# Two of the four late modulation parts weighed and added up on VectorE, in place of sums of every strip on TensorE

## The diff under test

Parts f = 1 and f = 2 are no longer summed unit by unit on TensorE. VectorE multiplies each of their units, all 128 x 1024 elements, by the conditioning value of its partition, once for the context and once for the latents, and adds it to two accumulators (`weigh`). When eight units are in, TensorE sums each accumulator over its partitions, in one round of four strips for the context and one for the latents (`weighed_sums`), with columns of ones that are zero elsewhere. The units of f = 1 now stream in the keys, where VectorE weighs them at the places that `WEIGHED` names. Those of f = 2 are weighed in z, one to a round, and 7 taps of the convolution stand in each round in place of 13; what is left of the taps comes later. The four units of f = 3 that stood in z are summed after round 4. The diff leaves out the new tile, the semaphores and the setting of `first_cols`.

```diff
@@ -77,9 +77,9 @@
     m = lambda n: [("MB", 0, k) for _, k in zip(range(n), mb)]
     items = [("K01", 0)] + m(2) + [("K", 1, 0), ("Q", 0)] + m(1) + [("Q", 1), ("SC", 0)] + m(3) + [("K", 1, 1)]
     for h in range(2, H):
-        items += m(1) + [("K", h, 0), ("SC", h - 1), ("Q", h), ("K", h, 1)]
-
-    items += [("RG", 0), ("RG", 1), ("MS",)] + [("RG", i) for i in range(2, NBANK)] + [("SC", H - 1), ("MC",), ("SK",)]
+        items += m(1) + [("K", h, 0)] + ([("WS",)] if h == H - 1 else []) + [("SC", h - 1), ("Q", h), ("K", h, 1)]
+
+    items += [("WC",), ("RG", 0), ("RG", 1), ("MS",)] + [("RG", i) for i in range(2, NBANK)] + [("SC", H - 1), ("MC",), ("SK",)]
     assert next(mb, None) is None
     return items
 
@@ -90,10 +90,18 @@
 GAP_SUMS = [("MB", MF - 1, k) for k in range(KB // 2, KB)]
 
 
+MOD_SEQ = {1: 0, 0: 1, 2: 2, 3: 3}
+WEIGHED_AT = {("MB", f, k): KB * x + k for x, f in enumerate((1, 2)) for k in range(KB)}
+
+WEIGHED = {("Q", 0): [0], ("SC", 0): [1], ("K", 1, 1): [2], ("K", 2, 0): [3, 4, 5], ("SC", 1): [6], ("K", 2, 1): [7]}
+LATE_SUMS = {4: [("MB", MF - 1, k) for k in range(KB // 2)]}
+
+
 def stream_units():
 
     units = []
     for it in EARLY:
+        units += [("MB", 1, k) for k in WEIGHED.get(it, ()) if it[0] != "K"]
         if it[0] == "K01":
             units += [("K", 0, 0)] + PAIRS[0] + [("K", 0, 1)] + [u for pair in PAIRS[1:] for u in pair] + [("K", 1, 0)]
         elif it[0] == "Q":
@@ -104,10 +112,12 @@
             units += [("RG", 2 * it[1]), ("RG", 2 * it[1] + 1)]
         elif it[0] in ("K", "MB") and it not in units:
             units.append(it)
+        units += [("MB", 1, k) for k in WEIGHED.get(it, ()) if it[0] == "K"]
     units += [("RG", n) for n in range(2 * NBANK, 16)]
     for j in range(KB):
         units += [("U", j), ("U", j + KB)]
-    units += [("MB", f, k) for f in range(1, MF) for k in range(KB) if ("MB", f, k) not in GAP_SUMS]
+    for k in range(KB):
+        units += [("MB", 2, k)] + LATE_SUMS.get(k, [])
     units += [("SV", e) for e in range(4)]
     for h in range(H):
         for x in (0, 1):
@@ -128,7 +138,7 @@
 OF_CORE = ("SK", "SV")
 SHARED = [u for u in UNITS if u[0] not in OF_CORE]
 MINE = [u for u in UNITS if u[0] in OF_CORE]
-SUMMED = [u for u in UNITS if u[0] == "MB"]
+SUMMED = [u for u in UNITS if u[0] == "MB" and u not in WEIGHED_AT]
 SUMMED_AT = {u: n for n, u in enumerate(SUMMED)}
 
 NM2 = 4
...
@@ -317,7 +328,10 @@
         dist, dmask, dback = rg_.put("dist", [4, DC]), rg_.put("dmask", [DC]), rg_.put("dback", [DC])
         ident = at("ident", [P], G + 16 * DC)
         rg_ = Region(G, GSIZE)
-        rgs, bgs = rg_.put("rgs", [16, OWN]), rg_.put("bgs", [16, OWN])
+        rgs = rg_.put("rgs", [16, OWN])
+        macc = at("macc", [2, KB, P], rg_.off)
+        bgs = rg_.put("bgs", [16, OWN])
+        assert 2 * KB * P <= 16 * OWN
         sg, sr = rg_.put("sg", [2, WIN]), rg_.put("sr", [2, 2, OWN])
         rsum_off = rg_.off
         rinv_off = room(T * 4)
...
@@ -384,7 +399,9 @@
         LAST = DONE["K", H - 1, 1]
         V_DONE = USED["V", H - 1, 3]
 
-        mod_bank = lambda f: 7 if f == 2 else 6
+        mod_bank = lambda f: {1: 7, 2: 5}.get(f, 6)
+        turned_at = lambda f: ps[:, mod_bank(f) if f else 7, 16 * (f == 1):16 * (f == 1) + 16]
+        weighed_into = lambda f, w: p32[:, :, H - 2 + w, :] if f == 1 else macc[:, w, :, :]
 
         def summed(f):
 
@@ -409,6 +426,8 @@
                             sp.wait_ge(pe_pair, old[1] % KB + 1)
                         elif old in SPLIT_AT:
                             sp.wait_ge(w_lo, SPLIT_AT[old] + 1)
+                        elif old in WEIGHED_AT:
+                            sp.wait_ge(macc_ok, 2 * WEIGHED_AT[old] + 2)
                         elif old in SUMMED_AT:
                             sp.wait_ge(pe_sums, SUMMED_AT[old] + 1)
                         else:
...
@@ -715,28 +735,48 @@
                     hi, lo = parts(u)
                     dve.tensor_tensor(lo[:, :, :], slot(u)[:, :, :], hi[:, :, :].bitcast(F32), ALU.subtract).then_inc(w_lo, 1)
 
+                def weigh(f, k):
+
+                    u = ("MB", f, k)
+                    loaded(dve, u)
+                    if (f, k) == (1, 0):
+                        dve.wait_ge(pe_split, DONE["K", 0, 1])
+                    for w in (0, 1):
+                        c, into = cond[:, w, k:k + 1], weighed_into(f, w)
+                        if k == 0:
+                            mm = dve.tensor_scalar(into, slot(u)[:, :, :], c, None, ALU.mult)
+                        else:
+                            dve.wait_ge(macc_ok, 2 * WEIGHED_AT[u] - 1 + w)
+                            mm = dve.scalar_tensor_tensor(into, slot(u)[:, :, :], c, into, ALU.mult, ALU.add)
+                        mm.then_inc(macc_ok, 1)
+
                 def mod_rows(f):
 
-                    dve.wait_ge(pe_sums, summed(f))
+                    if f in (1, 2):
+                        dve.wait_ge(macc_sums, f)
+                    else:
+                        dve.wait_ge(pe_sums, summed(f))
                     dve.tensor_copy(flat(rows[:, :, :]), ps[:, mod_bank(f), 0:2 * P]).then_inc(mrow_ok, 1)
 
                 def mod_part(f):
 
                     b = MG + KB * f
                     by_half = lambda t_: t_.rearrange("p (j x) -> p x j", x=2)
-                    turned = ps[:, mod_bank(f) if f else 7, 0:16].rearrange("p (x j w) -> p x j w", x=2, w=2)
-                    dve.wait_ge(mc_full, f + 1)
+                    turned = turned_at(f).rearrange("p (x j w) -> p x j w", x=2, w=2)
+                    dve.wait_ge(mc_full, MOD_SEQ[f] + 1)
                     for w in (0, 1):
                         mo = dve.tensor_tensor(by_half(mod[:, b:b + KB, w]), turned[:, :, :, w], by_half(v(V_BM + b, KB)), ALU.add)
                     mo.then_inc(mod_ok, 1)
                     if b == M_SC2:
-                        dve.wait_ge(mod_ok, f + 1)
+                        dve.wait_ge(mod_ok, MOD_SEQ[f] + 1)
                         for w in (0, 1):
                             mo = dve.scalar_tensor_tensor(scale2[:, :, w], mod[:, b:b + KB, w], 1.0, v(V_N2), ALU.add, ALU.mult)
                         mo.then_inc(mod_ok, 1)
 
 
-                dve.wait_ge(init_ok, 5)
+                dve.wait_ge(init_ok, 6)
+                for w in (0, 1):
+                    dve.tensor_copy(first_cols[:, w, w:w + 1], ones[:, 0:1]).then_inc(cols_ok, 1)
                 dve.wait_ge(cond_sig, 1)
                 dve.tensor_tensor(flat(cond[:, :, :]), v(V_CC, 2 * KB), cond_s[:, :], ALU.mult).then_inc(cond_ok, 1)
                 dve.wait_ge(cond_ok, 1)
@@ -900,6 +940,9 @@
                 for it in EARLY:
                     for u in AHEAD.get(it, ()):
                         low(SPLIT_AT[u])
+                    if it[0] != "SC":
+                        for k in WEIGHED.get(it, ()):
+                            weigh(1, k)
                     if it[0] == "K01":
                         dve.wait_ge(rrow_ok, G3)
                         norm_k(0, 0)
@@ -922,11 +965,17 @@
                         weigh_scores(it[1])
                         if it[1] + 1 < H:
                             norm_k(it[1] + 1, 0)
+                            for k in WEIGHED.get(it, ()):
+                                weigh(1, k)
                             decay_mask(it[1] + 1)
                             rotate_k0(it[1] + 1)
                     elif it[0] == "K" and it[2] == 1:
                         norm_k(it[1], 1)
                         rotate_k1(it[1])
+                    elif it[0] == "WS":
+                        mod_rows(1)
+                    elif it[0] == "WC":
+                        mod_part(1)
                     elif it[0] == "MS":
                         mod_rows(0)
                 mod_part(0)
@@ -1019,18 +1068,17 @@
                                              scale1[:, k, 1:2], zt[:, :].rearrange("p (h n) -> p h n", h=H),
                                              ALU.mult, ALU.add).then_inc(z_ok, 1)
                     if k < KB - 1:
-                        conv_taps(13)
-                    if k in (2, 5):
-                        mod_rows(k // 3 + 1)
-                    if k in (3, 6):
-                        mod_part(k // 3)
+                        weigh(2, k)
+                        conv_taps(7)
 
                 for d in (0, 1):
                     for h in range(H):
                         dve.wait_ge(eq_ok, H * d + h + 1)
                         dve.tensor_tensor(qs[:, d, 2 * h:2 * h + 2, :], q[:, 2 * h:2 * h + 2, OC:], each(eq[:, d, h, :], 2),
                                           ALU.mult).then_inc(qs_ok, 1)
+                weigh(2, KB - 1)
                 conv_taps(63)
+                mod_rows(2)
 
                 def center_y(h):
                     dve.wait_ge(mu_full, h + 1)
@@ -1049,9 +1097,11 @@
                     dve.tensor_tensor(yh, yh, rgs[:, 4 * h:4 * h + 4, :], ALU.mult).then_inc(yg_ok, 1)
 
```

(53 more changed lines are left out.)

## The computation

```python
cond = silu(c_ctx), silu(c)                  # one vector of 1024 for the context, one for the latents
mod = cond @ w_mod + b_mod                   # 6 parts of 1024
sh1, sc1, g1, sh2, sc2, g2 = split(mod, 6)
h = rmsnorm(x, norm1_g) * (1 + sc1) + sh1
u, q, k, v, rg, bg = split(h @ w_in)         # u -> GLU -> depthwise conv of width 31 -> A
                                             # q, k, v -> retention in two directions -> B
x = x + g1 * ((sigmoid(ga) * A + sigmoid(gb) * B) @ w_out)
h2 = rmsnorm(x, norm2_g) * (1 + sc2) + sh2
x = x + g2 * (relu(h2 @ w_mlp1) ** 2 @ w_mlp2)
```

## The kernel as it stood

| what | us |
| --- | --- |
| time before, median of 3 runs | 602.15 |
| lowest and highest of them | 601.18, 602.75 |
| the profiled execution's own time | 601.06 |
| its span on the slowest core | 599.2 |
| TensorE matmul busy in the span | 579.9 |
| VectorE busy in the span | 342.9 |
| ScalarE busy in the span | 165.1 |
| GpSimd busy in the span | 61.5 |

### One profiled run, no edit

One profiled execution on the slowest core, in us unless ns is written; L12 is line 12 of the kernel. 1 busy time (PEld: TensorE's weight loads), 2 busy tenths in 40 slices (PEclk: granted clock), 3 DMA queues, 4 the chain that ended last, 5 costly groups with the idle time before them and its releaser, 6 DMA issues.

```text
span 599.2 us, 10411 instructions; the slowest of 8 cores (597.8 to 599.2 us)
## 1 busy us (share of the span) xinstructions
PE 579.9 (97%) x4386; PEld 550.2 (92%) x4386; DVE 342.9 (57%) x726; ACT 165.1 (28%) x268; POOL 61.5 (10%) x44
## 2 busy tenths in 40 slices
PE   4799999999999999999999999999999999999996
PEld 3587999999999999977789999999998999999996
DVE  4477887557365959977789743600124212276774
ACT  4565513131203430000020123810001111165651
POOL 0000221212104600000000714000000000000000
PEclk9799999999999999999999999999999999999999
DMA  8999955232139998845646899999998998899931
GB/s 233 327 327 330 306 182 188 71 107 70 41 134 292 294 337 285 235 122 206 247 147 205 254 278 311 313 273 273 257 276 254 281 289 275 265 265 341 295 136 40
DMA packets 37919, 140.21 MB, mean 234 GB/s; under 512 B 4208, under 2 KB 4336, under 8 KB 37616
## 3 DMA queue, kind: packets, MB, share of 16 engines
q1 hardware_dynamic: 37872, 139.54, 74.9%
HBM read 138.41 MB, written 1.11 MB: 233 GB/s over the span
## 4 chain that ended last, share of the span: by engine, by line
PE 95%; DMA 2%; DVE 1%; issue 0%; ACT 0%; SPq 0%; DVEq 0%
PE ps L1271 46%; PE ps L1263 13%; PE ps L1389 8%; PE ps L1503 8%; PE ps L1230 3%; PE ps L1505 3%; PE ps L1189 2%; PE ps L1352 2%; PE ps L1418 2%; PE ps L1312 2%; DMA ring<-w_shared 2%; PE ps L1168 1%; PE ps L1245 1%; PE ps L1176 1%; PE ps L1384 0%
## 5 line engine op out<-in xcount | busy, mean ns | idle before, releaser
L1271 PE MATMUL ps<-hown,ring 128*128 128x144 f32 (+1 forms) x896 | 118.1, 293 | 0.0
L1271 PEld LDWEIGHTS ps<-hown,ring 128*128 128x128 f32 x896 | 116.8, 190 | 0.4 <-ACT q L583 0.4
L971 DVE SCALAR_TENSOR_TENSOR conv<-glu,vec,conv 128x192 f32<-128x192 f32 x240 | 81.7, 416 | 0.0
L1271 PEld LDWEIGHTS ps<-h,ring 128*128 128x128 f32 x512 | 63.0, 190 | 0.7 <-issue 0.5
L1271 PE MATMUL ps<-h,ring 128*128 128x144 f32 x512 | 63.4, 286 | 0.0
L1503 PE MATMUL ps<-hidp,m2hi 128*128 128x288 f32 x256 | 62.8, 339 | 0.0
L1505 PE MATMUL ps<-hidp,m2lo 128*128 128x144 f32 x248 | 57.0, 230 | 0.0
L1503 PEld LDWEIGHTS ps<-hidp,m2hi 128*128 128x128 f32 x256 | 47.7, 189 | 0.0
L1505 PEld LDWEIGHTS ps<-hidp,m2lo 128*128 128x128 f32 x248 | 47.4, 191 | 0.0
L716 DVE TENSOR_TENSOR m2lo<-ring,m2hi 128x1024 fp32r<-128x1024 f32 x32 | 38.1, 1222 | 15.7 <-ACT m2hi L518 15.7
L518 ACT ACTIVATE m2hi<-ring 128x1024 fp32r<-128x1024 f32 x32 | 33.0, 1053 | 10.3 <-PE ps L1503 6.3
(11 more groups left out here) (216 smaller groups left out, 875.2 us busy)
## 6 DMA issues: line engine op xcount, KB each, us to landing
ring<-w_shared SPq DMA_DIRECT2D x232, 512.0 KB, 6.4
xT<-x_t SPq DMA_DIRECT2D x8, 576.0 KB, 17.6
xraw<-x_rows SPq DMA_DIRECT2D x8, 512.0 KB, 9.2
ring<-w_mine SPq DMA_DIRECT2D x6, 512.0 KB, 5.6
dist<-dist_t SPq DMA_DIRECT2D x1, 2080.0 KB, 25.8
rope<-rope_t SPq DMA_DIRECT2D x1, 1024.0 KB, 19.2
xo<-x_own SPq DMA_DIRECT2D x1, 576.0 KB, 9.4
y_t<-outb SPq DMA_DIRECT2D x2, 288.0 KB, 2.2
```

What stands on the lines that cost most here:

```text
L971: dve.scalar_tensor_tensor(grid(conv[:, k, :]), src, w, grid(conv[:, k, :]), ALU.mult, ALU.add).then_inc(cv, 1)
L1271: mm = pe.matmul(out, slot(u)[:, k, :], rhs(k), start=(first and k == 0), stop=(last and k == KB - 1))
```

## On the chip

Run time stayed within half a per cent, up by 0.32%.

The changed kernel takes 604.09 us (median of 8 runs) against 602.02 us for the kernel before (8 runs). The ratio is 1.0032, with a 95% interval of 1.002 to 1.0044: it is slower by 0.3%. One of the eight executions on each side was far slower than the rest (631.84 us before, 677.63 us after) and is left out of the ratio. In the profiled execution the slowest core's span grew from 599.2 to 602.2 us.

What follows compares the result with a forecast made beforehand. The prediction took TensorE to bound the kernel where the change acts: 7.6 us of units off, 1.9 us of strips back, -5.7 us; less 0.6 us for two shrinking margins, -5.1 us, so 597.0 us, range 595.3 to 600.2.

Steps and rivals of the forecast that it cites:

- TensorE bounds the kernel, and the gain lies on its chain: Through the z stage the chain of waits never leaves TensorE; the whole -5.7 us falls on that chain.
- A unit's sum costs 0.48 us: On TensorE in z: three units cost 1.43 us, one 0.48 us; 16 units taken off give 7.6 us.
- The four rounds of strips cost 1.9 us: On TensorE: four rounds of four strips, two per part, each about one unit long, give back 1.9 us.
- Three units fit into the pause of 7.5 us in the keys, the others nearly so: VectorE in the keys: 2.4 us a unit, three where it idled 7.52 us, others one or two to a pause; most fit.
- VectorE and TensorE level in z at 6.0 us a round: In z: a VectorE round about 6.0 us against TensorE's 6.0 us; two PSUM banks absorb a small lag.
- The late ring slot costs about a microsecond: First values may wait a microsecond for weights, part 2's last unit freeing its slot late; 0.6 us covers this and squares.
- The convolution's squares keep about 1 us of slack: Squares summed by 371.3 us, read at 376.6 us; TensorE sooner, more taps late: perhaps 1 us of slack left.
- The named way to the other side: VectorE behind in keys and z, 0.8 us in eight z rounds, late taps 2 us: 604.0 us; slower overall 0.06.
- The sum of work: On TensorE's chain: 7.6 us taken off, 1.9 us given back, the turning into columns only moved: -5.7 us.

## Review

### Why the prediction was wrong

It forecast 597.0 us and a clear gain; the changed kernel took 604.09 us against 602.02 us. The main cause of the loss is one ring slot: the last unit of the second scale is weighed behind the query scalings, so its slot came free at 314.0 us, and TensorE, which had begun the heads' values at 312.0 us, stood 4.5 us for the weights that were to be issued next, and then needed 2.5 us more than usual for its next 24 matmuls at the lower clock. With that unit weighed about 7 us sooner, reckoned from the start of the values, and all work kept, the kernel took 598.87 us and the wait was gone from all cores; weighed 10 taps of the convolution later, it took 608.4 us. A second, smaller loss was one unit of the keys' weights that landed late: with it alone put forward the kernel took 602.0 us, and with both put right 595.76 us.

Step by step:

- **TensorE bounds the kernel, and the gain lies on its chain: right.** The z stage shrank from 58.2 to 48.6 us.
- **A unit's sum costs 0.48 us: right for the unit alone, too small for a round.** A z round with three units took 7.43 us in the kernel before (288.31 to 295.74 us in its chain) and one without takes 5.79 us (273.94 to 279.73). That is 0.55 us for a unit: the small context matmuls ahead of a round took 0.36 us behind units' strips, in both kernels, and 0.17 us where no strips stood before them.
- **The four rounds of strips cost 1.9 us: right.** One pair is 1.00 us in the chain, so all four rounds are 2.0 us. Behind each pair the next matmuls are 0.2 us longer, which the sum did not hold.
- **Three units fit into the pause of 7.5 us in the keys, the others nearly so: right for VectorE's time, but a step was missing.** TensorE never stood for the weighing itself. But a weighed unit also holds its slot until VectorE is done, and two more units now stand in the stream ahead of the second half of head 1's keys. Before the change that unit was issued at 80.8 us with nothing in front of it and landed 3.3 us later. In the changed kernel its slot came free one query unit, 2 us, later, and two other units were issued 0.5 and 0.9 us ahead of it, when VectorE let go of a slot at 82.0 us: it was issued at 82.9 us, landed only at 91.5 us, and TensorE lost 2.2 us. With that unit alone put forward in the stream, the kernel took 602.0 us. The prediction had no term for this. How much is due to the later slot and how much to the two units in front stays open.
- **VectorE and TensorE level in z at 6.0 us a round: right.** VectorE's round took 5.95 us and TensorE's 5.79 us, and TensorE never waited for z.
- **The late ring slot costs about a microsecond: the step that failed.** The prediction named the wait and its cause, and took off 0.6 us for it and for the squares (below) together. It cost 4.5 us of wait and 2.5 us of slow clock on the slowest core, and every core waited at least 1.3 us. What was mis-sized is the landing: a unit that has the queue to itself landed 3.3 us after its issue, two units had to land here, and from the slot's freeing to the first matmul on the new weights 5.3 us passed on core 4 (310.4 to 315.7 us) and 8.1 us on core 5 (314.1 to 322.2 us). The slow clock behind the wait had no term at all.
- **The convolution's squares keep about 1 us of slack: right that nothing waits for them, the slack was 1.9 us.** In the changed kernel GpSimd ended their sum at 377.7 us and TensorE read it at 379.6 us:

```profile
L1517 PE MATMUL ps<-csq,ones_d x2: 286/286/286, 379.6 to 379.7; 128*128 128x144 f32 x2
...
L527 POOL TENSOR_TENSOR csq<-csq x1: 495/495/495, 377.2 to 377.2; 128x144 f32<-128x144 f32 x1
```

  With both units put right, where TensorE comes sooner, the sum ended at 369.5 us and was read at 371.5 us: 2.0 us.

- **The named way to the other side was VectorE falling behind in z and the late taps: neither came.** The slower outcome had another mechanism, the two late loads. By its own terms that way would also have given more than the 604.0 us named for it: 597.0 + 8 x 0.8 + 2 = 605.4 us. That the measured 604.09 us lies beside that figure is chance.

The sum of work was thus sound within 0.6 us: with both units loaded in time the kernel took 595.76 us, 6.3 us below the kernel before, where the arithmetic of the units gave 5.7.

Why the landing took longer on some cores, the traces show in part. DMA traffic of cores 4 and 5 in the changed kernel (stretch, busy time of TensorE, TensorE's weight load, VectorE, ScalarE and GpSimd, the granted clock, DMA share and GB/s), then core 5 around its wait:

```profile
core 4: us, PE busy (x) PEld busy (x) DVE busy (x) ACT busy (x) POOL busy (x), PEclk, DMA share, GB/s
314.00:316.00 2.00, 0.37 (x3) 0.33 (x3) 2.00 (x8) 0.41 (x1) 0.00 (x0) 1.00 1.02 399
316.00:318.00 2.00, 2.00 (x19) 2.00 (x18) 2.00 (x8) 0.00 (x0) 0.00 (x0) 1.00 1.03 420
318.00:320.00 2.00, 2.00 (x20) 2.00 (x19) 2.00 (x7) 0.00 (x0) 0.00 (x0) 1.00 0.99 383
```

```profile
core 5: us, PE busy (x) PEld busy (x) DVE busy (x) ACT busy (x) POOL busy (x), PEclk, DMA share, GB/s
314.00:316.00 2.00, 2.00 (x19) 2.00 (x18) 2.00 (x8) 0.00 (x0) 0.00 (x0) 1.00 0.08 6
316.00:318.00 2.00, 1.71 (x15) 1.51 (x13) 2.00 (x8) 0.26 (x1) 0.00 (x0) 1.00 0.90 229
318.00:320.00 2.00, 0.00 (x0) 0.00 (x0) 2.00 (x8) 0.15 (x1) 0.00 (x0) 1.00 1.01 301
322.00:327.00 5.00, 4.80 (x21) 4.83 (x22) 5.00 (x16) 0.00 (x0) 0.00 (x0) 0.51 1.01 314
327.00:340.00 13.00, 13.00 (x112) 13.00 (x111) 7.91 (x24) 0.82 (x2) 4.23 (x2) 1.00 0.78 244
```

Core 4's burst moved 399 GB/s while core 5 had hardly begun (6 GB/s), and 420 and 383 GB/s in the next 4 us; core 5's own burst, begun while core 4's still ran, got 229 and 301 GB/s in those. In each of the pairs 0 and 1, 2 and 3, 4 and 5, 6 and 7 the core whose slot came free first waited 1.3 to 1.6 us and the other 3.6 to 4.5 us. The late cores are also the four that had lost 1.5 to 2.6 us in the keys, but that isn't what sets them apart at the values: with the key unit put forward no core waited in the keys, and still the core of each pair whose slot came free first waited 1.7 to 2.0 us for these weights and the other 3.5 to 4.5 us, on cores 6 and 7 with the slots freed only 0.1 us apart. The Trainium skill says, in HBM Reference, section Specifications (TRN2), that the two cores of a memory domain share its bandwidth of about 716 GB/s, and that one alone reaches about 425 GB/s. The trace agrees: 399 GB/s on core 4 with little beside it, and 420 + 229 = 649 and 383 + 301 = 684 GB/s when both streamed. But from 320 to 322 us the pair moved only 256 + 277 = 533 GB/s with all its DMA engines busy, which sharing alone doesn't explain. That sharing is what made the second core of a pair so late was not tested by a run of its own; why the core that comes first is served first stays open too.

### What to carry to other kernels

When work moves from one engine to another, the buffers that it reads are freed by the new engine, at the new engine's place in its own order: follow each slot to the transfer that takes it next, and ask when that transfer's reader wants it. Units put into a shared stream shift every later unit to another slot, so a stall can show at a unit that the change never touched. Price such a late slot with the whole time from freeing to use (here 5.3 to 8.1 us for two transfers of 512 KB), not with a transfer's share of the bandwidth, and look at the clock behind the wait.

### What the runs showed of the hardware

- **A wait of 4.5 us cost 7 us.** On core 5 the granted clock was 0.76 from 318 to 322 us, in the wait, and 0.51 from 322 to 327 us, after it: the lower level, 1.2 GHz. 16 matmuls took 4.18 us in place of 1.96 us, and from 327 us the clock was 1.00 again. On core 0 of the same execution, a wait of 3.8 us at the same place left the clock at 1.00. Nor is a short wait safe: with the key unit put forward, core 6 waited 1.9 us there, its clock was 0.50 from 318 to 320 us, and 16 matmuls took 3.02 us. The length of the wait alone doesn't say whether the clock falls. The chain of that core 6:

```profile
311.04 4.98 DMA ring<-w_shared
...
316.16 3.02 PE ps L1332 x16
```

- **The bytes of a burst start well behind its issue.** Core 5's slot was freed at 314.06 us and the load issued at 314.09 us; its DMA engines had nothing else to move, yet from 314 to 316 us they moved 6 GB/s, and 229 GB/s only in the next 2 us. Core 0, whose slot was freed at 314.48 us, moved 0 and then 125 GB/s in the same two stretches.
- **Waits differ within pairs of cores.** The kernel before kept its cores within 597.8 to 599.2 us; the changed one spread them from 593.4 to 602.2 us, and loading both units in time brought them back to within 2 us.
